# Hybrid attention and short-convolution layer on eight cores: a rebuilt prologue and end, and three moved waits

**Profiler page.** One profiled execution on the slowest core, in us unless ns is written; L12 is line 12 of the kernel. 1 busy time (PEld: TensorE's weight loads), 2 busy tenths in 40 slices (PEclk: granted clock), 3 DMA queues, 4 the chain that ended last, 5 costly groups with the idle time before them and its releaser, 6 DMA issues.

```text
span 5552.9 us, 67721 instructions; the slowest of 8 cores (5534.4 to 5552.9 us)
## 1 busy us (share of the span) xinstructions
PE 5349.6 (96%) x29632; PEld 2762.8 (50%) x29632; DVE 1014.6 (18%) x1500; ACT 808.3 (15%) x1595; POOL 217.1 (4%) x415
## 2 busy tenths in 40 slices
PE   1799999999999999999999999999999999999998
PEld 1344556556544444445555555555555444444443
DVE  3100155665510000001111111011111001111022
ACT  2100044554630000000000000000000000000001
POOL 0000000000000000000000000000000000000010
PEclk9899999999999999999999999999999999999999
DMA  5455544444474444445555555555555556665485
GB/s 172 97 115 114 113 78 88 84 96 82 93 161 103 95 95 95 95 95 103 95 89 99 89 97 90 99 91 99 91 99 91 110 114 151 151 154 174 152 265 197
DMA packets 114659, 634.75 MB, mean 114 GB/s; under 512 B 12000, under 2 KB 20192, under 8 KB 60352
## 3 DMA queue, kind: packets, MB, share of 16 engines
q0 software_dynamic: 56112, 413.17, 41.4%
q1 hardware_dynamic: 58256, 217.26, 10.8%
HBM read 940.76 MB, written 109.05 MB: 189 GB/s over the span
## 4 chain that ended last, share of the span: by engine, by line
PE 92%; DMA 3%; DVE 3%; ACT 1%; issue 1%; SPq 0%; DVEq 0%; POOL 0%; ACTq 0%; POOLq 0%
PE ps L276 69%; PE ps L570 10%; PE ps L866 7%; PE ps L614 3%; DVE hnb L309 1%; DMA xt<-x_ext 1%; DMA out<-oA 1%; PE ps L509 1%; ACT junk L301 1%; PE ps L495 1%; PE ps L446 1%; PE ps L318 1%; PE ps L583 1%; DVE sM L456 0%; DMA agT<-ag_sp 0%
## 5 line engine op out<-in xcount | busy, mean ns | idle before, releaser
L276 PE MATMUL ps<-hT,wr 128*128 128x512 bf16 (+1 forms) x15808 | 3003.8, 352 | 2.2 <-ACT gst L652 1.2
L276 PEld LDWEIGHTS ps<-hT,wr 128*128 128x128 bf16 x15808 | 1546.3, 98 | 1454.5 <-issue 6.3
L570 PE MATMUL ps<-hT,wr 128*128 128x512 bf16 x3136 | 700.4, 380 | 0.0
L570 PEld LDWEIGHTS ps<-hT,wr 128*128 128x128 bf16 x3136 | 307.0, 98 | 342.8 <-issue 2.2
L866 PE MATMUL ps<-wr,mT 128*128 128x512 bf16 x2048 | 448.3, 382 | 14.5 <-DVE rso_s L898 10.1
L276 PE MATMUL ps<-agT,wr 128*128 128x512 bf16 x2048 | 450.4, 380 | 9.7 <-DMA agT<-ag_sp 9.7
L276 PE MATMUL ps<-cbT,wr 128*128 128x512 bf16 x2048 | 442.2, 379 | 0.0
L866 PEld LDWEIGHTS ps<-wr,mT 128*128 128x128 bf16 x2048 | 201.6, 99 | 261.3 <-issue 23.6
L276 PEld LDWEIGHTS ps<-agT,wr 128*128 128x128 bf16 x2048 | 200.3, 98 | 254.8 <-issue 15.6
L276 PEld LDWEIGHTS ps<-cbT,wr 128*128 128x128 bf16 x2048 | 200.4, 98 | 241.6
L100 POOL DMA_DIRECT2D wr<-w_in x272 | 144.5, 531 | 3951.6 <-PE ps L276 2988.0
(11 more groups left out here) (73 smaller groups left out, 1823.2 us busy)
## 6 DMA issues: line engine op xcount, KB each, us to landing
wr<-w_in POOLq DMA_DIRECT2D x272, 1024.0 KB, 8.9
wr<-wo_bf SPq DMA_DIRECT2D x64, 1024.0 KB, 6.0
wr<-w_a POOLq DMA_DIRECT2D x32, 1024.0 KB, 9.0
wo_bf<-w_o POOLq DMA_DIRECT2D x32, 1024.0 KB, 16.1
wr<-w_b POOLq DMA_DIRECT2D x32, 1024.0 KB, 9.1
xt<-x_ext SPq DMA_DIRECT2D x10, 2048.0 KB, 9.2
sg_sp<-sgst SPq DMA_DIRECT2D x32, 512.0 KB, 10.9
sgl<-sg_sp SPq DMA_DIRECT2D x16, 1024.0 KB, 7.2
```

What stands on the lines that cost most here:

```text
L276: e.matmul(o, l, r, start=s, stop=p))
L570: e.matmul(o, l, r, start=s, stop=p))
```

**Old kernel.**

| what | value |
|---|---|
| median of 3 runs | 5550.6 us (5550.59 to 5551.71) |
| the profiled execution | 5554.47 us |
| its span on the slowest core (core 1) | 5552.9 us |
| spans of the eight cores | 5534.4 to 5552.9 us |
| granted TensorE clock, mean | 0.987 to 0.989 |
| TensorE, VectorE, ScalarE busy on core 1 | 96%, 18%, 15% |

**Task.**

```
h  = RMSNorm(x) * gain_pre
p  = h @ W_in                 # q | k | v | attn_gate | B | C | xc | conv_gate | merge_A | merge_B
a  = attention(rotary(q), rotary(k), v)      # 32 heads, 8 of keys, window of 128 both sides, a sink per head
yA = (a * silu(attn_gate)) @ W_A
c  = conv3(C * xc) ;  yB = (B * c * silu(conv_gate)) @ W_B
m  = sigmoid(merge_A + b) * yA + sigmoid(merge_B + b) * yB
x  = x + RMSNorm(m @ W_o) * gain_post
```

**Change tried.**

- **Prologue.** The identity, x tile 1 in four quarters, the gain, tile 2 in quarters and tile 3 are asked for first, with three x buffers; POOL's first two weights wait for the gain, the third and fourth for x tiles 4 and 6; the other constants come later. The tiles go in the order 1 to 8, 9, 0. Their transposes use banks 6 and 7 only. Gates 0 to 3 are cut in four parts of 256 own tokens (32 matmuls each), which are put between the tiles as these become ready: two parts after tile 2, four after tile 4, six after tile 6, four after tile 8. Gates 4 to 31 follow as before, with the transposes of tiles 9 and 0 ahead of gates 6 and 7.
- **Attention.** The maximum becomes a piece of its own (`unit_M`); the order in a slot is R, P, drain, scores, transposes, value product, gate product, maximum, exponentials.
- **Branch A.** Three merge gates ahead of the first `emit_YA`, with three buffers gA.
- **Merge.** The output projection's first step waits for the last but one merged tile; its last step waits for the last one.
- **End.** Stores of tiles 0 and 1 have a semaphore per quarter, and tiles 6 and 7 wait for the quarter they overwrite. The last two x quarters are loaded into a buffer that tile 4 frees, and asked for while tile 4 is finished. The last quarter is combined and stored in two halves. POOL no longer waits for the stores.

As `pair` starts from another count, the bank pairs of the later stages are shifted.

```diff
+        load(0)
+        state["tgb"] = cx.dma("sp", gbc[:], gprebc_d, gsem)
+        load(1)
+        load(2)
+        weights(0, [state["tgb"]])
+        weights(1, [state["tgb"]])
+        for n in (0, 1):
+            square(n)
+            transpose(n)
+            load(n + 3)
+        weights(2, xld[4])
+        gate_part(0, 0)
+        gate_part(1, 0)
+        for n in (2, 3):
+            square(n)
+            transpose(n)
+            load(n + 3)
+        weights(3, xld[6])
+        gate_part(0, 1)
+        gate_part(1, 1)
+        gate_part(2, 0)
+        gate_part(2, 1)
+        for n in (4, 5):
...
+        gate_out(0, 0, 0, ag_t[0, 1])
+        gate_out(1, 0, 1, ag_t[1, 1])
+        for h in range(3):
+            gate_part(h, 2)
+        for c in range(3):
+            gate_part(3, c)
+        square(6)
+        transpose(6)
+        load(9)
+        for (s_t, d_t) in [(bm, bm_d), (sinkb, sink_d), (convw, convw_d), (convb, convb_d), (masks, masks_d)]:
+            ct = cx.dma("sp", s_t[:], d_t, csem)
+        square(7)
+        transpose(7)
+        for h in range(4):
+            gate_part(h, 3)
+        square(8)
...
+        square(9)
+        np_[0] = 3
+        for h in range(4, NQH):
+            if h in (6, 7):
+                transpose(h + 2)
...
-            m2 = cx.op("dve", lambda e, hp=hp, uc=uc: e.reduce_max(nm[:, uc:uc + 2], sM[hp][:], AX.X, negate=True),
-                       waits=[m1])
-            s_ready[u] = m2
+            s_ready[u] = m1
...
-                at_slot(unit_E, 0)
                 at_slot(unit_V, 4)
                 at_slot(unit_O, 4)
+                at_slot(unit_M, 0)
+                at_slot(unit_E, 0)
...
-        emit_LA(0)
-        emit_LA(1)
+        for j in range(3):
+            emit_LA(j)
         for j in range(KC):
             emit_YA(j)
-            if j + 2 < KC:
-                emit_LA(j + 2)
+            if j + 3 < KC:
+                emit_LA(j + 3)
...
             if kc == 0:
-                waits = waits + fl(bfree[base + t], m_done)
+                waits = waits + fl(bfree[base + t], m_ready[KC - 2][half])
+            if kc == KC - 1:
+                waits = waits + [m_ready[KC - 1][half]]
...
-                    w = fl(store_done[tt - 6])
+            if tt >= 6 and c % 2 == 0:
+                w = [stored[tt - 6, c // 2]]
...
-                        finish(4 + t, "sp", [(7, 2), (7, 3)] if t == 2 else ())
+                        finish(4 + t, "sp", [(7, 2), (7, 3)] if t == 0 else ())
...
         cx.wait_only("sp", stores)
-        cx.wait_only("pool", stores)
```

More of the change, by code:

```diff
@@ L241, in build_nc @@
         csem = cx.new_sem("const")
-        xsem = [cx.new_sem("xld%d" % i) for i in range(2)]
+        xsem = [[cx.new_sem("xld%d_%d" % (i, p)) for p in range(4 if i < 2 else 1)] for i in range(10)]
+        isem = cx.new_sem("ident")
         gsem = cx.new_sem("gprel")
@@ L252, in build_nc @@
         wsem = cx.new_sem("wocast")
[L253 to L254 removed]
+        osem = [[cx.new_sem("ost%d_%d" % (i, p)) for p in range(4)] if i < 2 else [cx.new_sem("ost%d" % i)] * 4
+                for i in range(8)]
+        xrs = [cx.new_sem("xr%d" % i) for i in range(10)]
         hT = at("hT", [128, KC, EXT], BF16, SB_X)
@@ L293, in build_nc @@
-        tgb = cx.dma("sp", gbc[:], gprebc_d, gsem)
-        xt_free = [None, None]
-        hn_free = [None, None]
[L296 to L303, removed]
+        sgst = [at("sgst%d" % i, [128, TOK], F32, SB_END - 8224 + i * 4096) for i in range(2)]
@@ new lines, in build_nc, with load @@
+        bbf = [banks[i][:].bitcast(BF16) for i in range(8)]
+        junk = hT[:, :, 0:128]
+        tid = cx.dma("sp", identb[:], identb_d, isem)
+        ORDER = list(range(1, 9)) + [9, 0]
+        PARTS = {1: 4, 2: 4}
+        xld = {}
+        xt_free = [[], [], []]
+        hn_free = [None, None]
+        state = {"junk": None, "tgb": None, "tb": 0}
+        normed = {}
+        evs = {}
+        def load(n):
+            t = ORDER[n]
+            k = PARTS.get(t, 1)
+            w = D // k
+            xld[t] = [cx.dma("sp", xt[n % 3][:, p * w:(p + 1) * w], x_ext[t * 128:(t + 1) * 128, p * w:(p + 1) * w],
+                             xsem[n][p], waits=fl(xt_free[n % 3])) for p in range(k)]
@@ new lines, in square @@
+        def square(n):
+            t = ORDER[n]
+            b = n % 3
+            k = PARTS.get(t, 1)
+            w = D // k
+            for p in range(k):
+                col = t if k == 1 else 40 + p
+                o = junk[:, p * w // 128:(p + 1) * w // 128, :]
+                t_sq = cx.op("act", lambda e, b=b, o=o, p=p, w=w, col=col: e.activation(
+                    o, xt[b][:, p * w:(p + 1) * w].rearrange("p (k d) -> p k d", d=128), AF.Square,
+                    accum_out=st[:, col:col + 1]), waits=fl(xld[t][p], state["junk"]))
+                state["junk"] = t_sq
+            if k > 1:
+                t_sq = cx.op("dve", lambda e, t=t: e.reduce_sum(st[:, t:t + 1], st[:, 40:44], AX.X), waits=[t_sq])
+                state["junk"] = [state["junk"], t_sq]
@@ L337, in pair, with gate_bank, gate_part @@
             return p
-        sgst = [at("sgst%d" % i, [128, TOK], F32, SB_END - 8224 + i * 4096) for i in range(2)]
         sgst_free = [None, None]
         sg_spill = []
-        for h in range(NQH):
-            pb = pair()
+        ag_w = {}
+        ag_t = {}
+        def gate_bank(h, c):
+            return h if c < 2 else (4, 5, 0, 1)[h]
+        def gate_part(h, c):
+            si, lt = ag_w[h]
+            wt = ring.slots[si][:].rearrange("p (k c) -> p k c", c=128)
+            b = gate_bank(h, c)
+            a = (c % 2) * 256
+            for kc in range(KC):
+                tk = cx.op("pe", lambda e, o=banks[b][:, a:a + 256], l=wt[:, kc, :],
+                           r=hT[:, kc, 128 + c * 256:384 + c * 256], s=(kc == 0), p=(kc == KC - 1):
+                           e.matmul(o, l, r, start=s, stop=p),
+                           waits=fl(lt, evs[2 * c + 1], evs[2 * c + 2], bfree[b]) if kc == 0 else (),
+                           signal=(kc == KC - 1))
+            ag_t[h, c] = tk
+            if c == 3:
+                ring.free[si] = tk
@@ new lines, in gate_out, with weights @@
+        def gate_out(h, i, b, tk):
+            ea = cx.op("act", lambda e, h=h, i=i, b=b: e.activation(
+                sgst[h % 2][:, i * 512:(i + 1) * 512], banks[b][:, :], AF.Silu), waits=fl(tk, sgst_free[h % 2]))
+            bfree[b] = [ea]
+            if i == 1:
+                sgst_free[h % 2] = cx.dma("sp", sg_sp[h], sgst[h % 2][:], spl[h % 2], waits=[ea])
+                sg_spill.append(sgst_free[h % 2])
+        def weights(h, waits):
+            ag_w[h] = ring.load(w_in[T_AG + h], waits=waits)
@@ new lines, in build_nc @@
+        square(7)
[3 more added lines that the diff above has]
+        square(8)
+        for h in range(2):
+            gate_out(h, 1, gate_bank(h, 3), ag_t[h, 3])
+        for h in (2, 3):
+            gate_out(h, 0, h, ag_t[h, 1])
+            gate_out(h, 1, gate_bank(h, 3), ag_t[h, 3])
+        square(9)
[3 more added lines that the diff above has]
+                transpose(h + 2)
+            pb = {4: (6, 7), 5: (2, 3), 6: (4, 5), 7: (0, 1)}[h] if h < 8 else pair()
```

115 lines of the change are left out of this document (63 added, 52 removed).

**Effect.** The kernel now needs 1.7% less time.

The changed kernel is **faster**, by 1.7%: the ratio of its time to the time before is 0.9831, 95% interval 0.9802 to 0.9859 (less than 2%, and clear of no change), which on 5550.6 us is 5457 us (5441 to 5472). Forecast were 5453 us, range 5437 to 5480. The profiled execution took 5459.03 us, its slowest core (now core 0) 5457.1; the eight spans are 5449.5 to 5457.1 us.

What follows compares the result with a forecast made beforehand. TensorE, busy 96% of the span, was taken as the bound. Terms of -68.5, +2, -9.7, -2.1, -10.1 and -10.2 sum to -98.6 on 5552.9 us, giving 5454.3; forecast 5453 us against the median, range 5437 to 5480.

Steps and rivals of the forecast that it cites:

- Prologue, -68.5: Start to end of gates: earlier loads and gate blocks between tiles end the gates at 557.8 against 626.3, 68.5 us less.
- Blocks of 9, 16, 23 and 16 us: Prologue: gate blocks of 2, 4, 6 and 4 parts, each part 3.45 us, plus 2.2 us per block for half clock.
- The rule on the issue gap: Prologue: by the skill's matmul spacing, 256-column parts cost 8 us or more on top, 60 us less instead of 68.5.
- the rival of unhidden weight loads: Gate parts: weight loads not hidden under 256 columns, 256 more of them, 24 us; time 5477, chance 0.02.
- Attention, +2: Attention: gate product ahead of the maximum moves the wait from value to score matmuls, 2 us more (7 less to 12 more).
- Branch A, -9.7: Branch A: one more gate of 13.8 us covers all 9.7 us of waits for the attention output.
- Merge wait, -2.1: Start of output projection: waiting later for the last merged tile saves 2.1 of 3.1 us; about 1 us stays.
- Stores, -10.1: Output projection: VectorE waits only for the first stored quarter, so TensorE's 10.1 us wait for a bank goes.
- End, -10.2: End: POOL's drain finishes before the last store, which is half as large and takes 2.9 us plus 0.3; 10.2 less.
- the clock that stays low: Prologue rival: clock does not rise within the gate blocks, some 40 us more; time 5493, chance 0.06.
- the blocks that do not overlap: Prologue rival: late weights make gates hold transposes back, so 26 us of hidden normalising come back; time 5479, chance 0.08.
- VectorE as bound: Attention rival: VectorE's loop bounds every slot, slower than before; 5579 at 1 us of TensorE wait per slot, chance 0.02.

Runs made afterwards that it cites:

- the pairs kernel: Changed kernel with both x tiles of a pair squared and normalised before either is transposed; gates ended at 528.9 us (mean), 30.4 earlier than in the changed kernel.

**Why the prediction was right, and where its terms were off.**

The case that was forecast came about, and the sum is 3.4 us from core 1's measured -102.0. Some of that is luck: four terms were off by 2 to 3 us each, two on either side. And the sum was made for the one core that lost the most; the mean of the cores lost 92.3.

- **Prologue, -68.5: -65.6 in the mean, -68.8 on core 1.** The mechanism and its size held; the steps between are later by 8 us on core 0 and by 4 on core 1, and 5 us of that were paid back. Tile 1 landed at 12.6 instead of 10, the gain at 19.4 instead of 16, tile 2 at 32.8 (my bounds were 23 and 31), the second weight at 51.45 (41 to 47). Block 1 ended at 56.9 instead of 48.5, block 3 at 132.2 instead of 124, gate 4 started at 163 to 169 instead of 159.5. Two terms paid back. The last two tiles cost 3.3 us each on TensorE's path, not 4.7: it waits 1.4 us for a copy to free a bank, the rest is the matmuls. And a gate costs 13.81, not 13.89 (core 0: 561.4 - 168.1 - 2 x 3.3, over 28).
- **Blocks of 9, 16, 23 and 16 us:** 13.8, 16.29 and 23.27 measured on core 0 for the first three. The first was 5 us under-priced there: it waited 2.2 us for its second weight, and its matmuls were slow on both sides of that wait, 4.6 us more than twice the 3.49 of the earlier trace rows, where one charge of 2.2 was made. For the others the charge of 2.2 us for half clock is the difference between the 23.27 and the 21.12 of the pairs kernel, where no hole stands ahead of the block.
- **The rule on the issue gap** falls here: by the Trainium skill, "TensorE: Matmul & The Clock Gate", section on the back-to-back issue gap, a 512-column matmul costs about 131 ns and the weight loads weigh on short ones. Measured are 110 ns at 256 columns (21.12 us over 192) and 219 at 512 (10.74 over 49), so the rival of unhidden weight loads got nothing.
- **Attention, +2: +1.5,** of which +2.5 by the swap and -1.0 by the bank pairs. The place was right too: the wait moved from the value matmuls to the scores.
- **Branch A, -9.7: -6.3 (-7.9 on core 1).** The failing step is "One gate of 13.8 us more runs [...] All covered": I priced the cover and not what it does to the thing covered. The third gate brings a weight load, and the reload went from 41.5 to 48.1 us. Full cover takes four gates and gives -13.0 in the mean.
- **Merge wait, -2.1: -5.0 on core 1.** That about 1 us for a bank would stay was right (0.9 on core 1, 1.2 on core 0). What I left out is the clock. Behind the old wait of 3.15 us the first 16 matmuls came in 6.4 us instead of 3.5 on core 1; in the changed kernel none of those behind the 1.25 us wait of core 0 is slow.
- **Stores, -10.1: -13.2 on core 1,** and for the same reason. The 34 matmuls behind the 10.09 us stall took 10.43 us, 3.1 more than 34 of 217 ns (the row stands below this list). Six of the other cores had a shorter stall (1.6 to 7.0 us), so the mean of the stage is -8.7. The rest of core 1's -15.4 is the clock of the merge wait, less the bank (-1.7), and half a us less for a W_o weight. What went is TensorE's stall and not VectorE's wait: in the changed kernel VectorE still stood 4.8 to 16.9 us for a stored quarter (16.0 on core 0), and TensorE had its banks in time.
- **End, -10.2: -9.7 in the mean, -8.3 on core 1.** The drain was as forecast, the last store was not: "half as large and alone: 2.9 us" is wrong, as it landed 5.4 us after its issue on core 0 (3.3 to 5.4 on the eight cores), behind a queue of stores. The rows at hand said so: the old last store, issued when the combine ended at 5539.4, had let go of POOL by 5544.6, 5.2 us later; the 2.9 us are those of earlier stores. (And 13.5 less 2.9 and 0.3 is 10.3, not 10.2.) The 9.4 MB that the end moves take 30 us before and after.
- **Signs.** The gates ended near 558 (556 to 562), the drain began before the last store, and the value waits went and score waits came in, 11.0 us in all and close to the 12 that were to mean wrong. Two signs did not come: 3.4 to 5.8 us of waits for the attention output stayed, and VectorE stood over 5 us for a store in the output projection on seven cores. A block under 10 us came on two cores only (9.6, the first block).
- **Slowest core.** I carried core 1 over. Core 1 lost the most and came to 5450.9; the slowest is now core 0, at 5457.1, which is why the slowest span fell by 95.8 and not by 102.

The stall of the stores, in the timeline of TensorE before the change:

```profile
5361.94 10.43 PE L866 MATMUL ps<-wr,mT 128*128 128x512 bf16 x34 [10.09 <-DVE rso_s L898]
```

Of the rivals, the clock that stays low is refuted by the 1.00 in the third block, the blocks that do not overlap by the transposes of the next tile, which follow a block at once (91.05, normalised while it ran), VectorE as bound by the 14 waits and no more. One reading was missed outright: the prediction saw "ScalarE's order is still square, root, copies, next square" and charged the second tile's hole as given, 10 us three times over, where an order of its own would have shown it as the next thing to go.

**What to carry to other kernels.**

On core 1 a removed TensorE stall (3.15, 10.09 us) was worth its length and about 3 us of half clock behind it, and the one that stayed on core 0 (5.62) cost as much; behind 1.25 and 1.63 us nothing was slow. Count both when a wait goes, the second as a range: behind the same 3.15 us the eight cores had 1.3 to 2.9 us of it. Cover for a transfer can bring transfers of its own that lengthen what it covers, as the third gate did and the fourth did not, so size it by a run with one more. And when work is put between the steps of a serial loop, let the loop's next steps run ahead of it on the other engines: that order was worth 30 us here, a third of what the whole change gave.

**What the runs showed that was not expected.**

- POOL's drain at the end takes 8.06 us behind the last store (8059 and 8064 ns in two kernels) and 12 to 13 us beside stores. It costs nothing if it starts early enough, and all of it behind a wait for the last store.
- The reload of 8 MB took 6.5 us longer when a third 1 MB weight load was issued beside it, and no longer with a fourth that came 45 us after its start (some 41.5, 48 and 48 us).
- A wait of 2.1 us of TensorE in the attention was followed by a granted clock of 0.50 on seven cores of the kernel before, and on the eighth it was not. In the changed kernel, where it is 3.1 us, six cores of eight show it.
- The last 30 us moved 9.4 MB, some 315 GB/s, in either kernel, with the last store whole or in halves.
